# Squares of a norm summed by GpSimd in float32, then by two ones-matmuls instead of eight

## The diff under test

For norms 1 to 5 and tiles 0 to 2, ScalarE writes the squares in float32 as soon as a chunk of `x` is finished ("collect"), and GpSimd adds them up, chunk after chunk, into one float32 tile. For norm 2, tiles 0 and 1, GpSimd also squares. GpSimd then copies the sum into a bfloat16 tile (high) and subtracts that from the sum into another (low). TensorE adds both over the partitions with two ones-matmuls ("total"), in place of the eight sums. Tile 3 of each norm keeps its eight matmuls, and norm 0 is as before. In the FFN tails the total and the root stand behind the last gate projection of the next tile; in the two mixers two moments are popped per chunk instead of three, with 12 and 4 empty ones put in for norm 5. The diff also writes small helpers out in place (`mm`, `run`, `tt`, `ts`, `stt`, `copy`), with the same instructions; those hunks are left out.

```diff
+        low = [self.take_at(2048 * i, [128, TT], F32) for i in range(4)]
+        mid = [self.take_at(8192 + 2048 * i, [128, TT], F32) for i in range(4)]
+        top = [self.WB[:, 2048 + 1024 * i:3072 + 1024 * i].bitcast(F32) for i in range(4)]
+        self.squares = {1: low, 2: low, 3: low, 4: mid, 5: top}
...
 def norm_moments(t):
-    return [("sum", t, c) for c in range(NCH)] + [("rstd", t)] + [("norm", t, c) for c in range(NCH)]
+    return [("total", t), ("rstd", t)] + [("norm", t, c) for c in range(NCH)]
...
+    def norm_total(n, t):
+
+        sb = norm_banks(n, t)[0]
+        claim(sb, ("a_ln", n, t))
+        pe.wait_ge("g_high", n, t)
+        pe.go(eng.matmul(m.bank[sb], m.ones[:, :], m.sq[0], start=True, stop=False))
+        pe.wait_ge("g_low", n, t)
+        pe.go(eng.matmul(m.bank[sb], m.ones[:, :], m.sq[1], start=False, stop=True)).then_inc(*s.inc("m_sum", n, t, NCH - 1))
+        until[norm_banks(n, t)[1]] = ("v_h", n, t, NCH - 1)
...
@@ (TensorE, ffn_tail; ScalarE and VectorE alike)
             for j in range(TAILJ, NF):
                 for part in (up, gate):
                     part(f, j, t)
-                    for _ in range(2):
-                        if moments:
-                            moment(n, moments.pop(0))
-            if moments:
-                moment(n, moments.pop(0))
+
+            for _ in range(2):
+                if moments:
+                    moment(n, moments.pop(0))
             if t < NT - 1:
                 for c in range(NCH):
                     down(f, 3, t, c)
                     if moments:
                         moment(n, moments.pop(0))
+                    if n < 6:
+                        moment(n, ("collect", t, c))
...
@@ (attention, all three)
             attn_out(2, c, c % 4)
-            for _ in range(3):
+            for _ in range(2):
                 moment(2, moments.pop(0))
+            moment(2, ("collect", 2, c))
...
@@ (recurrent stage, all three)
+        moments = []
         for t in range(1, NT):
-            moments = norm_moments(t - 1)
+
+            moments += [("none",)] * (12, 0, 4)[t - 1] + norm_moments(t - 1)
             if t < NT - 1:
                 for c in range(NCH):
                     lru_out(t, c, c % 4, range(8))
-                    for _ in range(3):
+                    for _ in range(2):
                         if moments:
                             moment(5, moments.pop(0))
+                    moment(5, ("collect", t, c))
...
@@ (ScalarE)
+    def collect(n, t, c):
+
+        if n == 2 and t < 2:
+            return
+        act.wait_ge(*x_event(n, t, c))
+        if c > 2:
+            act.wait_ge("g_add", n, t, c - 2)
+        elif t > (2 if n == 2 else 0):
+            act.wait_ge("g_add", n, t - 1, NCH - 1)
+        elif n == 2:
+            act.wait_ge("g_add", 2, 1, NCH - 1)
+        elif n > 1:
+            act.wait_ge("g_add", n - 1, NT - 2, NCH - 1)
+        if c == 0:
+            if t > 1:
+                act.wait_ge("g_low", n, t - 2)
+            elif n > 1:
+                act.wait_ge("g_low", n - 1, NT - 2)
+        dst = m.squares[n][t % 2 if c == 0 else 2 + c % 2]
+        act.go(eng.activation(out=dst, in_=m.x[:, c, cols(t)], func=AF.Square)).then_inc(*s.inc("a_sq", n, t, c))
...
@@ (GpSimd)
+    def add_squares(n, t):
+
+        total, tmp = m.squares[n][t % 2], m.squares[n][2:4]
+        for c in range(NCH):
+            if n == 2 and t < 2:
+                x = m.x[:, c, cols(t)]
+                pool.wait_ge("v_xadd", 2 - 1, t, c)
+                if c == 0 and t == 0:
+                    pool.wait_ge("m_av", 7 * NS - 1)
+                    pool.wait_ge("m_score", 7 * NS - 1)
+                ins = pool.go(eng.tensor_tensor(out=total if c == 0 else tmp[c % 2], in0=x, in1=x, op=ALU.mult))
+                ins.then_inc(*s.inc("g_square", n, t, c))
+                pool.wait_ge("g_square", n, t, c)
+            else:
+                pool.wait_ge("a_sq", n, t, c)
+            if c > 0:
+                if c > 1:
+                    pool.wait_ge("g_add", n, t, c - 1)
+                pool.go(eng.tensor_tensor(out=total, in0=total, in1=tmp[c % 2], op=ALU.add)).then_inc(*s.inc("g_add", n, t, c))
+
+        if t > 0:
+            pool.wait_ge("m_sum", n, t - 1, NCH - 1)
+        elif n == 2:
+            pool.wait_ge("m_qks", 7, NT - 1, 1)
+        elif n > 2:
+            pool.wait_ge("m_sum", n - 1, NT - 1, NCH - 1)
+        pool.wait_ge("g_add", n, t, NCH - 1)
+        pool.go(eng.tensor_copy(out=m.sq[0], in_=total)).then_inc(*s.inc("g_high", n, t))
+        pool.wait_ge("g_high", n, t)
+        pool.go(eng.tensor_tensor(out=m.sq[1], in0=total, in1=m.sq[0], op=ALU.subtract)).then_inc(*s.inc("g_low", n, t))
...
@@ (GpSimd, its order; the same for norms 2 to 5 behind a weight load)
     pool.wait_ge("m_gate", 0, TAILJ - 1, NT - 1)
     load_pair(0)
+    for t in range(NT - 1):
+        add_squares(1, t)
     pool.wait_ge("m_gate", 0, TAILJ, NT - 1)
     load_pair(1)
```

More of the change, by code:

```diff
@@ L295, with collected, collect_moments @@
 FIRST_SQ = {("sum", 0): 0, (0, 0): 1, (0, 1): 2, (2, 0): 3}
+def collected(n, t):
+    return 0 < n < 6 and t < NT - 1
+def collect_moments(t):
+    return [("collect", t, c) for c in range(NCH)]
 def norm_moments(t):
-    return [("sum", t, c) for c in range(NCH)] + [("rstd", t)] + [("norm", t, c) for c in range(NCH)]
+    return [("total", t), ("rstd", t)] + [("norm", t, c) for c in range(NCH)]
 def last_tile(moments, normed):
@@ L374, in norm_sum @@
         src = m.sqw[t % 2][c] if n == 0 else m.sq[c % 2]
-        mm(m.bank[sb], m.ones[:, :], src, c == 0, c == NCH - 1).then_inc(*s.inc("m_sum", n, t, c))
+        pe.go(eng.matmul(m.bank[sb], m.ones[:, :], src, start=c == 0, stop=c == NCH - 1)).then_inc(*s.inc("m_sum", n, t, c))
         if c == NCH - 1:
             until[norm_banks(n, t)[1]] = ("v_h", n, t, NCH - 1)
+    def norm_total(n, t):
[6 more added lines that the diff above has]
+        until[norm_banks(n, t)[1]] = ("v_h", n, t, NCH - 1)
     def moment(n, what):
-        if what[0] in ("sum", "add"):
+        if what[0] == "total":
+            norm_total(n, what[1])
+        elif what[0] in ("sum", "add"):
             norm_sum(n, what[1], what[2])
@@ L412, in down @@
             pe.wait_ge("v_prod", f, j, t)
-            ins = mm(m.bank[b], m.wb[k][:, c * 128:(c + 1) * 128], m.slots[:, k, cols(t)],
-                     j == rows[0], j == rows[-1])
+            ins = pe.go(eng.matmul(m.bank[b], m.wb[k][:, c * 128:(c + 1) * 128], m.slots[:, k, cols(t)], start=j == rows[0], stop=j == rows[-1]))
         ins.then_inc(*s.inc("m_down", f, p, t, c))
@@ L462, in qk @@
             pe.wait_ge("v_h", 1, t, kc)
-            ins = mm(m.bank[bank], w[:, kc, which * 128:(which + 1) * 128], m.h[:, kc, cols(t)],
-                     kc == 0, kc == NCH - 1)
+            ins = pe.go(eng.matmul(m.bank[bank], w[:, kc, which * 128:(which + 1) * 128], m.h[:, kc, cols(t)], start=kc == 0, stop=kc == NCH - 1))
         if half == 1:
@@ L471, in qk_sum @@
         src = m.E[2][:, which, :] if p == 0 else m.sq[which]
-        mm(m.bank[bank], m.bones[:, :], src, True, True).then_inc(*s.inc("m_qks", p, t, which))
+        pe.go(eng.matmul(m.bank[bank], m.bones[:, :], src, start=True, stop=True)).then_inc(*s.inc("m_qks", p, t, which))
     def value(p, kt, bank):
@@ L524, in weigh @@
             hs = slice(hh * 64, (hh + 1) * 64)
-            mm(m.bank[4][hs, osl], m.V[:, i % 4, kt, hs], E[:, hh, 0:b - a], first, last)
+            pe.go(eng.matmul(m.bank[4][hs, osl], m.V[:, i % 4, kt, hs], E[:, hh, 0:b - a], start=first, stop=last))
         for hh in range(2):
             hs = slice(hh * 64, (hh + 1) * 64)
-            ins = mm(m.bank[5][hs, osl], m.ones[:, hs], E[:, hh, 0:b - a], first, last)
+            ins = pe.go(eng.matmul(m.bank[5][hs, osl], m.ones[:, hs], E[:, hh, 0:b - a], start=first, stop=last))
         ins.then_inc(*s.inc("m_av", g))
@@ L789, in rstd @@
         act.wait_ge("a_ln", n, t)
-        run(m.bank[rb], m.rs[t % 2], AF.Exp, scale=-0.5).then_inc(*s.inc("a_rstd", n, t))
+        act.go(eng.activation(out=m.bank[rb], in_=m.rs[t % 2], func=AF.Exp, scale=-0.5)).then_inc(*s.inc("a_rstd", n, t))
     def moment(n, what):
-        if what[0] in ("sum", "square"):
+        if what[0] == "collect":
+            collect(n, what[1], what[2])
+        elif what[0] == "square":
             square(n, what[1], what[2])
@@ L844, in raw @@
             act.wait_ge("v_qk", 0, t - 2, which)
-        run(m.raw[t % 2][:, which, :], m.bank[2 * (t % 2) + which], AF.Copy).then_inc(*s.inc("a_raw", 0, t, which))
+        act.go(eng.activation(out=m.raw[t % 2][:, which, :], in_=m.bank[2 * (t % 2) + which], func=AF.Copy)).then_inc(*s.inc("a_raw", 0, t, which))
     def qk_norm2(t):
@@ L850, in qk_norm2 @@
             act.wait_ge("v_qk", 0, t - 1, 1)
-        run(m.rs2[:, :], m.pair[2], AF.Ln, scale=1.0, bias=64.0 * EPS).then_inc(*s.inc("a_qln", 0, t))
```

(78 more changed lines are left out.)

103 lines of the change are left out of this document (48 added, 55 removed).

## The computation

```python
def rms_norm(x, gain):
    xf = x.astype(jnp.float32)
    y = xf * lax.rsqrt(jnp.mean(xf * xf, axis=-1, keepdims=True) + NORM_EPS)
    return (y * gain.astype(jnp.float32)).astype(x.dtype)

def swiglu_ffn(h, w_in, w_out):
    gate, up = jnp.split(h @ w_in, 2, axis=-1)
    return (jax.nn.silu(gate) * up) @ w_out
...
    for layer in range(DEPTH):
        x = x + 0.5 * swiglu_ffn(rms_norm(x, norm_ffn_pre[layer]),
                                 ffn_pre_w_in[layer], ffn_pre_w_out[layer])
        h = rms_norm(x, norm_mix[layer])
...
        x = x + 0.5 * swiglu_ffn(rms_norm(x, norm_ffn_post[layer]),
                                 ffn_post_w_in[layer], ffn_post_w_out[layer])
```

## The kernel as it stood

| | before |
|---|---|
| median of 3 runs | 2651.86 us (2651.35 to 2651.95) |
| profiled execution | 2653.41 us, span 2651.7 us |
| spans of the 8 cores | 2643.3 to 2651.7 us |
| TensorE busy | 2514.6 us (95%) |
| VectorE busy | 1166.1 us (44%) |
| ScalarE busy | 799.7 us (30%) |
| GpSimd busy | 344.0 us (13%) |
| chain that ended last | PE 87%, DVE 4%, ACT 4%, issue 3%, DMA 1% |

### Profiler output for the unedited kernel

How to read it: one execution, slowest core, us unless ns; L and a number is a source line. 1 busy time by engine, 2 the same in 40 slices (tenths; PEclk the granted TensorE clock), 3 DMA queues, 4 the chain that set the end, 5 groups by cost and what they waited for, 6 DMA issues and landing times.

```text
span 2651.7 us, 30078 instructions; the slowest of 8 cores (2643.3 to 2651.7 us)
## 1 busy us (share of the span) xinstructions
PE 2514.6 (95%) x11989; PEld 1121.3 (42%) x12224; DVE 1166.1 (44%) x1811; ACT 799.7 (30%) x1237; POOL 344.0 (13%) x340
## 2 busy tenths in 40 slices
PE   6999999999998999999999999999778699999999
PEld 2444444444443344444444444444233234444444
DVE  4234243566666534243243424324577753423423
ACT  5110102577776420100142010014367532011010
POOL 0100000121212000000000000000168601000000
PEclk9999999999999999999999999999799899999999
DMA  6622321110103043322204332220111105231225
GB/s 156 88 28 36 48 32 21 28 33 17 33 5 48 1 56 44 48 30 39 38 11 56 42 50 29 40 40 11 16 23 27 22 14 73 35 56 29 33 43 116
DMA packets 56091, 105.83 MB, mean 40 GB/s; under 512 B 4624, under 2 KB 5776, under 8 KB 55952
## 3 DMA queue, kind: packets, MB, share of 16 engines
q0 software_dynamic: 44288, 83.90, 22.3%
q1 hardware_dynamic: 11664, 19.99, 3.0%
HBM read 179.37 MB, written 8.39 MB: 71 GB/s over the span
## 4 chain that ended last, share of the span: by engine, by line
PE 87%; DVE 4%; ACT 4%; issue 3%; DMA 1%; POOL 0%; SPq 0%; another core or an unknown queue 0%; ACTq 0%; DVEq 0%; POOLq 0%
PE psC L366 26%; PE psA L366 26%; PE psB L366 25%; PE psD L366 10%; DVE act L1063 2%; ACT scr L757 1%; ACT wb L757 1%; DVE h L1063 1%; DMA x<-xT 1%; ACT sqr L757 1%; DVE act L1060 1%; ACT rstd L757 1%; ACT L757 0%; SPq L1615 0%; ACT psD L757 0%
## 5 line engine op out<-in xcount | busy, mean ns | idle before, releaser
L366 PE MATMUL psA<-h,wa 128*128 128x512 bf16 x3043 | 736.8, 383 | 24.8 <-DVE scr L1066 16.3
L366 PE MATMUL psB<-h,wa 128*128 128x512 bf16 x2917 | 698.1, 380 | 3.1
L757 ACT ACTIVATE scr<-psA 128x512 bf16<-128x512 f32 (+2 forms) x393 | 238.7, 607 | 1420.3 <-PE psA L366 1409.7
L1055 DVE TENSOR_TENSOR act<-scr,psB 128x512 bf16<-128x512 bf16 x352 | 242.0, 688 | 956.6 <-PE psB L366 933.9
L366 PE MATMUL psC<-act,wb 128*128 128x512 bf16 x2757 | 611.4, 379 | 3.2
L366 PEld LDWEIGHTS psA<-h,wa 128*128 128x128 bf16 x3104 | 305.4, 99 | 403.3 <-DVE scr L1066 19.5
L1063 DVE SCALAR_TENSOR_TENSOR x<-psC,x 128x512 f32<-128x512 f32 x512 | 354.0, 692 | 219.4 <-PE psC L366 216.3
L366 PEld LDWEIGHTS psB<-h,wa 128*128 128x128 bf16 x2976 | 291.8, 98 | 352.5 <-issue 3.5
L366 PEld LDWEIGHTS psC<-act,wb 128*128 128x128 bf16 x2816 | 274.2, 98 | 334.2 <-DVE x L1063 73.9
L1398 POOL DMA_DIRECT2D wa<-ffn_win x88 | 62.5, 710 | 1246.1 <-PE psB L366 1177.4
L757 ACT ACTIVATE sqr<-x 128x512 bf16<-128x512 f32 x160 | 94.1, 624 | 110.0 <-DVE x L1063 41.9
(11 more groups left out here) (126 smaller groups left out, 1607.5 us busy)
## 6 DMA issues: line engine op xcount, KB each, us to landing
wa<-ffn_win POOLq DMA_DIRECT2D x88, 512.0 KB, 7.3
wb<-ffn_wout POOLq DMA_DIRECT2D x88, 256.0 KB, 8.2
x<-xT SPq DMA_DIRECT2D x32, 256.0 KB, 14.1
outT<-x SPq DMA_DIRECT2D x32, 256.0 KB, 3.5
wa<-attn_win POOLq DMA_DIRECT2D x8, 768.0 KB, 8.4
wa<-lru_win POOLq DMA_DIRECT2D x8, 512.0 KB, 6.2
scr<-bias_tab SPq DMA_DIRECT2D x8, 256.0 KB, 4.2
wb<-attn_wout POOLq DMA_DIRECT2D x6, 256.0 KB, 5.3
```

The source lines that it names most:

```text
L366: return pe.go(eng.matmul(out, w, x, start=start, stop=stop))
L757: return act.go(eng.activation(out=out, in_=in_, func=func, **kw))
L1055: return dve.go(eng.tensor_tensor(out=out, in0=in0, in1=in1, op=op))
```

## Expected

TensorE was taken to bound the kernel where the change acts. From 2651.9 us, less 19.4 for matmuls and 4 for waits on squares, plus 3 for GpSimd waits, came 2631.5; predicted 2631 us, range 2625 to 2641.

## Measured

Faster: a run takes 1.1% less time than it did.

The changed kernel takes 2623.97 us (median of 4 runs, 2623.46 to 2624.35) against 2651.9 us: a ratio of 0.9886, 95% interval 0.9855 to 0.9918 (the two medians alone give 0.9895). That is 27.9 us less, where the prediction had 20.9 us less and a range that ended at 2625 us. The profiled execution took 2623.46 us, with a span of 2621.9 us on its slowest core. In some executions of every kernel the cores of one die were granted a lower clock and the time was longer; medians and ratios here leave these out.

The account below looks back on a forecast made before the run.

Parts of the forecast that it names:

- 90 ones-matmuls fewer: Six of eight ones-matmuls removed for 3 tiles of 5 norms: 19.4 us less, all on TensorE's path.
- The price of a matmul: On TensorE, a pair of ones-matmuls holds it 0.43 us, so each costs 0.215 us.
- The pauses for squares: TensorE waited 7.8 us for ScalarE's squares; part belongs to tile 3, so 4 us counted as removed.
- GpSimd in the FFN tails: In FFN tails, 4.8 us of work after a tile's last x-add against 6.9 us of matmuls: no wait.
- GpSimd in the mixers: Waits for GpSimd's sums: 2 us behind the recurrent stage and 1 us behind attention.
- The way to the other side: GpSimd's float32 streams slow VectorE's x-adds and norms by a quarter, stalling TensorE 29 us: 2657 us; slower given 0.03.

## Looking back

### Why the prediction had the direction and missed the size

The change made the kernel faster, as was forecast, but by 27.9 us instead of 20.9. The main cause of the gain is what was named first, 90 ones-matmuls fewer on TensorE's path, 19.4 us. What made it larger than forecast is that TensorE also stopped pausing for ScalarE's squares between the sums, which was worth about 13.2 us and had been put at 4.

**The price of a matmul, right.** The prediction took 0.215 us for each, from the distance of two starts. Putting six more ones-matmuls ahead of each total lengthened each FFN tail from 59.77 to 63.65 us, 0.216 us for each of 18.

**The pauses for squares, the step that failed.** The prediction added up the waits of TensorE for squares, 7.8 us over the span, and counted 4 us of them as removed, taking the rest for waits of tile 3, which keeps its eight sums. Three things were wrong with it.
- Of the 7.8 us listed, 7.6 were at tiles 0 to 2 and 0.2 at tile 3. The share for tile 3 had not been read from the trace.
- The list of waits is not the list of pauses. In the tail of FFN 0 one tile lost 0.87 us at its third and fourth sum, and the list names 0.39. Two such tiles in each of three tails are 5.2 us.
- The pauses behind the mixers were not worked out from the starts at all. There three sums stand in a row with two buffers for squares, so a square of 0.63 us has to pass between two sums that are 0.216 us apart. Tiles 0 to 2 lost 8.0 us there, and the list names 5.3.

The runs give the sizes. Eight buffers for the squares, with all eight matmuls kept, shortened the stretches behind the mixers by 3.09 us (attention) and 4.07 us (recurrence), left the FFN tails at 65.38 us, and brought the kernel to 2644.6 us. Squaring early in the FFN tails too shortened each by another 1.73 us, 5.19 in all, and the kernel took 2641.4 us. A last 0.89 us stood at the first three sums behind attention, where ScalarE came late to the squares; with eight buffers it was still there, and in the changed kernel, where GpSimd makes those squares, it is gone. That makes 13.2 us. So in the tails the cause was not the buffers but ScalarE's order: the third square stood behind a silu and that silu's table load (1.28 us), as ScalarE's timeline of the kernel before shows (the third sum starts at 463.64):

```profile
461.17 1.28 ACT L757 ACT_TABLE_LOAD   x1 [9.48 <-PE psA L366]
462.47 0.60 ACT L757 ACTIVATE scr<-psA 128x512 bf16<-128x512 f32 x1
462.96 2.25 ACT L757 ACTIVATE sqr<-x 128x512 bf16<-128x512 f32 x4
```

The change removes these causes, since the squares of tiles 0 to 2 are made when x is ready, and no matmul waits for a single one of them.

**GpSimd in the FFN tails, right.** Forecast were 4.8 us from the last x-add of a tile to the low part, against 6.9 us of matmuls ahead of the total, so no wait. Measured on the slowest core: 4.74 us in the tail of FFN 0, 439.15 to 443.89, with the two ones-matmuls at 445.86, and no wait for GpSimd in any tail.

**GpSimd in the mixers, too small, and right in one place of two.** Forecast were 3 us of waits: 2 behind the recurrent stage and 1 behind attention. With GpSimd's additions for those two norms (and most of its squares) cut to an eighth, the stretches lost 4.8 us: 3.5 behind the recurrent stage, nothing behind attention, and 1.25 in the last pair of heads, which the prediction had left out. On three cores the wait behind the recurrent stage cost another 1.3 us, since the granted clock fell behind it.

**The way to the other side, wrong for the tails.** The strongest rival was that GpSimd's streams slow VectorE's x-adds and norms by a quarter, for 2657 us (a sum that leaves out the 3 us of waits; with them it is 2660). It had been given little chance, since the x-add reads PSUM. Beside 63 additions of GpSimd in the tails the x-add stayed at 0.69 us and the norm at 0.74, both of which read one operand from PSUM. It was true in one place: in the last pair of attention heads VectorE multiplies two SBUF tiles of 512 bfloat16 columns, and beside GpSimd the longest of these grew from 0.43 to 1.48 us, on which TensorE waited once for 1.06 us (VectorE, then TensorE, changed kernel):

```profile
889.90 1.48 DVE L1211 TENSOR_TENSOR scr<-scr 128x512 bf16<-128x512 bf16 x1
...
891.44 0.35 PE L548 MATMUL psC<-scr,wb 128*64 128x384 bf16 x2 [1.06 <-DVE scr L1211]
```

In the same stretch the addition to x, which reads PSUM, stayed at 0.69 us. The last pair lasted 54.09 us, 52.79 before, and 52.84 with the short additions. This split by operands is the one the Trainium skill makes in "GPSIMD Engine Reference", section 1, Specifications: its SBUF interfaces are shared with VectorE, with "contention with DVE instructions in a 2-port perf mode or with two SBUF inputs". By that rule the trace agrees: the x-add and the norm, with one SBUF tensor, did not move, and the multiplication did.

**The sum as it was.** 19.4 us of matmuls and 13.2 us of pauses, less 4.8 us for GpSimd: 27.8 us, where the prediction's terms gave 20.4. The 7.4 us missed are the second of these terms (+9.2), with the third (-1.8) against it. Of the pauses all but the last 0.9 us were removed by a run of their own; that 0.9 is read from the traces.

### What to carry to other kernels

Where an engine's matmuls follow each other closely, measure a pause by the distance between starts less the number of matmuls times their undisturbed distance (0.216 us here), over the whole stretch; the list of waits showed less than half of the pause in an FFN tile. Read from the trace, too, to which tile each listed wait belongs, before a part of them is set aside. A chain of small matmuls that another engine feeds costs its hand-overs as well as its matmuls, and nearly half of such a gain can be had without touching the matmuls, here by eight buffers and earlier squares (12.4 us of the 27.8 in the stretches). Before work is moved to GpSimd, look at the operands that VectorE reads in that stretch: beside a float32 addition an operation with one operand in PSUM was undisturbed, one with two in SBUF was not.

### What the runs showed of the hardware beyond that

- GpSimd needs about 1.27 us for a float32 addition of 512 columns, 1.04 for a square, 0.61 for a copy to bfloat16 and 1.16 for the subtraction. These did not depend on VectorE's x-adds and norms running beside them: the 63 additions in the tails took 1.26 to 1.28 us each. In the last pair of heads, where VectorE multiplies two SBUF tiles, the longest addition took 1.53 us and the copy 0.69.
- The recurrent stage, which no experiment touched, took on core 0 from the end of the FFN tail ahead of it to the output projection of tile 1 270.2 us in the kernel before, 268.5 in the changed one, 263.3 with eight buffers, 269.3 with early squares, 267.2 with six more sums and 269.2 with short additions. It holds waits of TensorE for weights that DMA brings (7.1 and 5.3 us before) and a granted clock under full speed (0.89 over the stretch before, 0.92 with eight buffers). Why it differs was not settled. By it the span of one core differs by up to 7 us; the measured times, of the slowest of eight cores, came within 2.5 us of what was expected in every experiment. The FFN tails and the stretch behind attention repeat within 0.02 us on all eight cores of each kernel.
